# A two-layer hybrid decoder trunk: FFN weights kept as bf16 copies, and a new order around each layer's last chunk

**Profiler page.** How to read it: one execution, slowest core, us unless ns; L and a number is a source line. 1 busy time by engine, 2 the same in 40 slices (tenths; PEclk the granted TensorE clock), 3 DMA queues, 4 the chain that set the end, 5 groups by cost and what they waited for, 6 DMA issues and landing times.

```text
span 2994.0 us, 63528 instructions; the slowest of 8 cores (2963.7 to 2994.0 us)
## 1 busy us (share of the span) xinstructions
PE 2323.3 (78%) x24096; PEld 1496.2 (50%) x24096; DVE 1459.2 (49%) x2866; ACT 1195.7 (40%) x2511; POOL 409.1 (14%) x776
## 2 busy tenths in 40 slices
PE   0666777776776799999896687777778588998888
PEld 0454655565664344444444565566566444444443
DVE  2287677677677232112216666666666532211212
ACT  0355556556554124012215555555665423202211
POOL 1310110110110011111321011011011000111100
PEclk9778988988988999999997898898899799998999
DMA  8954443543533444965993243143233333696731
GB/s 212 207 160 134 153 142 110 159 135 105 165 123 107 107 85 78 201 131 75 183 200 121 61 125 107 54 132 114 74 104 111 85 48 52 141 171 143 140 88 57
DMA packets 173016, 366.94 MB, mean 123 GB/s; under 512 B 16432, under 2 KB 78512, under 8 KB 172720
## 3 DMA queue, kind: packets, MB, share of 16 engines
q0 software_dynamic: 82656, 200.85, 31.7%
q1 hardware_dynamic: 88912, 157.83, 16.6%
q10 hardware_dynamic: 1152, 4.19, 0.4%
HBM read 390.07 MB, written 60.29 MB: 150 GB/s over the span
## 4 chain that ended last, share of the span: by engine, by line
PE 57%; DMA 14%; DVE 10%; issue 9%; ACT 9%; DVEq 0%; POOL 0%; SPq 0%; ACTq 0%; POOLq 0%
PE PS L815 18%; PE PS L465 11%; PE PS L836 6%; DMA w_in_bf<-wbf 3%; PE PS L793 3%; DMA wbf<-w_in_bf 3%; PE PS L860 3%; DMA XN<-xend 2%; PE PS L454 2%; DMA BIG<-ada_w 2%; PE PS L615 2%; PE PS L625 1%; DVE BIG L1395 1%; DMA outT<-XN 1%; ACT HBF L954 1%
## 5 line engine op out<-in xcount | busy, mean ns | idle before, releaser
L815 PE MATMUL PS<-BIG,wbf 128*128 128x512 bf16 x2816 | 633.3, 385 | 35.2 <-DMA BIG<-h 28.5
L465 PE MATMUL PS<-HBF,wbf 128*128 128x256 bf16 x3456 | 453.1, 289 | 55.2 <-DMA wbf<-w_in 26.7
L815 PEld LDWEIGHTS PS<-BIG,wbf 128*128 128x128 bf16 x2816 | 274.2, 99 | 365.5 <-issue 53.0
L1772 DVE TENSOR_TENSOR BIG<-BIG,PS 128x512 bf16<-128x512 f32 x176 | 121.0, 688 | 620.5 <-PE PS L815 494.1
L465 PEld LDWEIGHTS PS<-HBF,wbf 128*128 128x128 bf16 x3456 | 340.6, 103 | 134.0 <-issue 70.1
L1898 POOL DMA_DIRECT2D wbf<-w_in_bf x378 | 202.7, 536 | 1308.3 <-PE PS L465 1229.9
L1281 ACT ACTIVATE BIG<-PS 128x512 f32<-128x512 f32 x176 | 104.8, 596 | 642.1 <-PE PS L815 641.9
L836 PE MATMUL PS<-BIG,wbf 128*128 128x512 bf16 x1056 | 236.7, 386 | 11.0 <-DMA wbf<-wd 10.5
L836 PEld LDWEIGHTS PS<-BIG,wbf 128*128 128x128 bf16 x1056 | 103.6, 99 | 139.6 <-issue 21.7
L793 PE MATMUL PS<-YAB,WOUT 128*128 128x256 bf16 x640 | 103.1, 298 | 66.1 <-DVE XO L1762 41.3
L1783 DVE SCALAR_TENSOR_TENSOR XO<-PS,MOD,XO 128x512 f32<-128x512 f32 x48 | 33.8, 747 | 226.4 <-PE PS L836 226.4
(11 more groups left out here) (261 smaller groups left out, 4513.6 us busy)
## 6 DMA issues: line engine op xcount, KB each, us to landing
wbf<-w_in_bf POOLq DMA_DIRECT2D x378, 256.0 KB, 3.2
BIG<-ada_w SPq DMA_DIRECT2D x88, 512.0 KB, 4.3
wbf<-wg POOLq DMA_DIRECT2D x88, 256.0 KB, 3.9
wbf<-wu POOLq DMA_DIRECT2D x88, 256.0 KB, 4.9
xmid<-XO SPq DMA_DIRECT2D x16, 1024.0 KB, 4.9
wbf<-w_in POOLq DMA_DIRECT2D x54, 256.0 KB, 6.7
w_in_bf<-wbf POOLq DMA_DIRECT2D x54, 256.0 KB, 6.7
wbf<-wd POOLq DMA_DIRECT2D x48, 256.0 KB, 7.7
```

The costliest lines, as they stand in the source:

```text
L465: last = pe.matmul(bk, WBF[n % NWB][:, k, :], HBF[:, k, :], start=k == 0, stop=k == 7)
L815: last = pe.matmul(by256(pb(2 * g + h)), WBF[n % NWB][:, k, :], H2[:, 2 * h:2 * h + 2, k, :], start=k == 0, stop=k == 7)
L1772: dve.tensor_tensor(ACTT[q % NQ][:, v // 2, v % 2 * 512:v % 2 * 512 + 512], SG[v % 2], pb(2 + v % 2), ALU.mult).then_inc(*f_dve.up("a", q, v))
```

**Old kernel.**

- runs, us: 2995.23, 2999.94, 3214.8; median 2999.94
- profiled execution, us: 2995.59; span of its slowest core 2994.0
- spans of the 8 cores, us: 2963.7 to 2994.0
- granted TensorE clock, mean: 0.906 to 0.914 of full speed
- busy: PE, PEld, DVE, ACT, POOL: 78%, 50%, 49%, 40%, 14%
- DMA: GpSimd's queue, SyncE's queue: 31.7%, 16.6% of the 16 engines' span
- HBM read, written: 390.07 MB, 60.29 MB

**Computes.**

```python
h = rmsnorm(x, norm1_g[l]) * (1.0 + sc1) + sh1
p = h @ w_in[l]                      # columns of three head groups
ya = rglru_mixer(...); yb = hgrn2_mixer(...); yc = rwkv7_mixer(...)
y = jnp.concatenate([ya, yb, yc], axis=-1) * mix_beta[l]
x = x + g1 * (y @ w_out[l])
h = rmsnorm(x, norm2_g[l]) * (1.0 + sc2) + sh2
x = x + g2 * ((jax.nn.silu(h @ w_gate) * (h @ w_up)) @ w_down)   # inner width 2816
```

**Modification.** Six things are changed together.

1. Gate, up and down weights are written back as bf16 copies at their first use (`kept` now holds for all first uses), and the second half reads the copies; so does WDR.
2. w_out of layer 0 is loaded behind the first 27 weights, that of layer 1 ahead of the fourth gate weight of its second half.
3. Half of an h2 load (two chunks) goes to XN or to the start of BIG, the other half to H2B; gate/up takes the first three weight pairs along half 0, then along half 1 (`GU`).
4. Beside the first gate/up stands only the scan, over 0.97 of it. `out`, `n2` and `n2b` stand beside the down product, whose results now go to banks 0 to 3; xmid and h2 of the last chunks are stored in between, and XB lies in XN and BIG for the first half.
5. The conditioning rows that ScalarE's queue loads in layer 0's first gate/up go to BIG instead of XN.
6. The final norm beside the last gate/up begins at 0.08 of it.

```diff
-DRAIN = {"scan": (0.0, 0.55), "out": (0.56, 0.72), "n2": (0.57, 0.72), "n2b": (0.76, 0.95)}
+DRAIN1 = {"scan": (0.0, 0.97)}
+DRAIN2 = {"out": (0.0, 0.36), "n2": (0.0, 0.3), "n2b": (0.38, 0.75)}
+LAST = {"fin": (0.08, 1.0)}
...
+GU = [(m, 0) for m in range(3)] + [(m, 1) for m in range(3)] + [(m, h) for m in range(3, NM) for h in range(2)]
...
+    gubf_d = [nc.dram_tensor(f"{g}_bf", [L, NM, 128, 8, 128], BF16, kind="Internal").ap() for g in ("wg", "wu")]
+    wdbf_d = nc.dram_tensor("wd_bf", [L, 8, 128, NM, 128], BF16, kind="Internal").ap()
...
-    H2 = BIG[:, 0:4096].bitcast(BF16).rearrange("p (u k t) -> p u k t", u=4, k=8)
+    H2A = [XN.rearrange("p k t -> p (k t)").bitcast(BF16).rearrange("p (u k t) -> p u k t", u=2, k=8),
+           BIG[:, 0:2048].bitcast(BF16).rearrange("p (u k t) -> p u k t", u=2, k=8)]
+    H2B = BIG[:, 2048:4096].bitcast(BF16).rearrange("p (u k t) -> p u k t", u=2, k=8)
...
-    XB = [XO[i // 2].rearrange("p k t -> p (k t)")[:, i % 2 * TBF:i % 2 * TBF + TBF] for i in range(4)]
+    XB = [[XNF[:, 0:TBF], XNF[:, TBF:2 * TBF], BIG[:, 16384:16384 + TBF], BIG[:, 16384 + TBF:16384 + 2 * TBF]],
+          [XOB[:, i * TBF:(i + 1) * TBF] for i in range(4)]]
...
     def pe_gu(pe, q):
-        for v in range(2 * NM):
-            h = v % 2
+        for v, (m, h) in enumerate(GU):
             if v == 0:
-                pe.wait_ge(*(gu_done(q - 1) if q % NQ else b_act.of("ln", q // NQ * NTB + NTB - 1)))
+                pe.wait_ge(*(f_dve.of("d", q - 1, 7) if q % NQ else b_act.of("ln", q // NQ * NTB + NTB - 1)))
...
     def pe_d(pe, q):
...
                     elif q % NQ == 0:
-                        pe.wait_ge(*o_dve.of(q // NQ * NTB + NTB - 1, 7))
-                        pe.wait_ge(*n_act.of("ln2", q // NQ * NTB + NTB - 1))
+                        pe.wait_ge(*gu_done(q))
...
     def tensor_program(pe):
...
-            weave(DRAIN, scan=pe_scan(pe, s), out=pe_out(pe, s), n2=pe_n2(pe, s - 1), n2b=pe_n2(pe, s), gu=pe_gu(pe, q0))
-            weave(d=pe_d(pe, q0))
+            weave(DRAIN1, scan=pe_scan(pe, s), gu=pe_gu(pe, q0))
+            weave(DRAIN2, d=pe_d(pe, q0), out=pe_out(pe, s), n2=pe_n2(pe, s - 1), n2b=pe_n2(pe, s))
...
-                weave(gu=pe_gu(pe, q0 + 1), fin=pe_fin(pe))
+                weave(LAST, gu=pe_gu(pe, q0 + 1), fin=pe_fin(pe))
...
     def gpsimd_program(pool):
...
+        def first(w):
+            return w[1] % (NTB if w[0] == "in" else NQ) == 0
         def kept(n):
-            return n >= 0 and WORDER[n][0] == "in" and WORDER[n][1] % NTB == 0
+            return n >= 0 and first(WORDER[n])
...
         def put_back(n):
             pool.wait_ge(*loaded(n))
-            pool.dma_start(out=wbf_d[WORDER[n][1] // NTB, WORDER[n][2]], in_=WBF[n % NWB][:]).then_inc(*st_w[n % NWB].up(n))
-        load_wout(0)
+            pool.dma_start(out=copy_of(WORDER[n]), in_=slot(n)).then_inc(*st_w[n % NWB].up(n))
...
+            if not first(w):
+                src = copy_of(w)
...
-            if w[0] == "d" and w[1] % NQ == NQ - 1 and w[2:] == (0, 0):
-                load_wout(w[1] // NQ + 1)
+            if n == NCK:
+                load_wout(0)
+            if w[0] == "g" and w[1] == NQ - 1 and w[2] == 3:
+                load_wout(1)
             if n >= NWB:
                 pool.wait_ge(*last_use(n - NWB))
                 if kept(n - NWB):
                     pool.wait_ge(*st_w[n % NWB].of(n - NWB))
...
     def sync_program(sp):
...
         def x_through_d(q):
...
+                if q % NQ == 0 and f == 2:
+                    store_mid(s)
+                    store_h2(s - 1)
+                if q % NQ == 0 and f == 5:
+                    store_h2(s)
+                    load_h2(q + 1, 1)
...
             s = s0 + NTB - 1
+            sp.wait_ge(*n_act.of("h", s, 7))
+            load_h2(q0, 0)
             sp.wait_ge(*a_dve.of("y", s))
             sp.wait_ge(*b_dve.of("y", s))
-            load_h2(q0)
-            store_h2(s - 1)
-            store_mid(s)
-            store_h2(s)
-            sp.wait_ge(*st_x.of(s))
-            for f in range(4):
-                load_xb(q0, f)
+            load_h2(q0, 1)
+            load_h2(q0 + 1, 0)
             sp.wait_ge(*f_pe.of("u", q0, 2 * NM - 1))
-            load_h2(q0 + 1)
+            if l < L - 1:
+                sp.wait_ge(*ada_dve.of(*ADA_FFN[-1]))
+            for f in range(4):
+                load_xb(q0, f)
             x_through_d(q0)
```

More of the change, by code:

```diff
@@ L343, in emit @@
     NSQF = [NSQ[i].rearrange("p a t -> p (a t)") for i in range(2)]
-    AFSLOT = [XN.rearrange("p k t -> p (k t)")[:, i * D:(i + 1) * D] for i in range(2)]
+    AFSLOT = [BIG[:, 16384 + i * D:16384 + (i + 1) * D] for i in range(2)]
     bones = CST[:, K_BO:K_BO + 128]
@@ L380, in emit @@
     ld_xn, ld_xo, st_x = sig("ld_xn", 16), sig("ld_xo", 16), sig("st_xmid", 16)
-    st_h2, ld_h2 = sig("st_h2", 16), [sig(f"ld_h2_{u}", 16) for u in range(4)]
+    st_h2, ld_h2 = sig("st_h2", 16), [sig(f"ld_h2_{u}", 16) for u in range(4 * NQ)]
     ld_xb, st_xb = [sig(f"ld_xb{i}", 16) for i in range(4)], [sig(f"st_xend{i}", 16) for i in range(4)]
@@ L814, in pe_gu @@
                 for k in range(8):
-                    last = pe.matmul(by256(pb(2 * g + h)), WBF[n % NWB][:, k, :], H2[:, 2 * h:2 * h + 2, k, :], start=k == 0, stop=k == 7)
+                    last = pe.matmul(by256(pb(2 * g + v % 2)), WBF[n % NWB][:, k, :], (H2B if h else H2A[q % NQ])[:, :, k, :], start=k == 0, stop=k == 7)
                 last.then_inc(*f_pe.up(name, q, v))
@@ L835, in pe_d @@
                     for m in range(m0, m1):
-                        last = pe.matmul(pb(4 + f % 2 * 2 + h), WBF[n % NWB][:, m - m0, :], ACTT[q % NQ][:, m, h * 512:h * 512 + 512], start=m == 0, stop=m == NM - 1)
+                        last = pe.matmul(pb(f % 2 * 2 + h + (4 if q % NQ else 0)), WBF[n % NWB][:, m - m0, :], ACTT[q % NQ][:, m, h * 512:h * 512 + 512], start=m == 0, stop=m == NM - 1)
                 last.then_inc(*f_pe.up("d", q, f, i))
@@ L1352, in scalar_program @@
             if l < L - 1:
-                weave(DRAIN, scan=act_scan(act, s), out=act_out(act, s), n2=act_n2(act, s - 1), n2b=act_n2(act, s), gu=act_gu(act, q0), amf=act_amf(act))
+                weave(DRAIN1, scan=act_scan(act, s), gu=act_gu(act, q0), amf=act_amf(act))
             else:
-                weave(DRAIN, scan=act_scan(act, s), out=act_out(act, s), n2=act_n2(act, s - 1), n2b=act_n2(act, s), gu=act_gu(act, q0))
-            weave(d=act_d(act, q0))
+                weave(DRAIN1, scan=act_scan(act, s), gu=act_gu(act, q0))
+            weave(DRAIN2, d=act_d(act, q0), out=act_out(act, s), n2=act_n2(act, s - 1), n2b=act_n2(act, s))
             if l < L - 1:
@@ L1897, in gpsimd_program @@
                     pool.wait_ge(*st_w[n % NWB].of(n - NWB))
-            pool.dma_start(out=dst, in_=src).then_inc(*ld_w[n % NWB].up(n))
+            pool.dma_start(out=slot(n), in_=src).then_inc(*ld_w[n % NWB].up(n))
             if kept(n - 3):
@@ L1935, in store_h2, with load_h2 @@
             sp.dma_start(out=h2_d[s], in_=H2T[:]).then_inc(*st_h2.up(s))
-        def load_h2(q):
-            for u in range(4):
+        def load_h2(q, h):
+            for u in (2 * h, 2 * h + 1):
                 sp.wait_ge(*st_h2.of(q * 4 + u))
-                sp.dma_start(out=H2[:, u], in_=h2_d[q * 4 + u]).then_inc(*ld_h2[u].up(q))
+                sp.dma_start(out=(H2B if h else H2A[q % NQ])[:, u % 2], in_=h2_d[q * 4 + u]).then_inc(*ld_h2[q % NQ * 4 + u].up(q))
         def load_xb(q, f):
             t0 = q % NQ * TBF
-            sp.dma_start(out=XB[f % 4], in_=mid_d[q // NQ][f, :, t0:t0 + TBF]).then_inc(*ld_xb[f % 4].up(q, f))
+            sp.dma_start(out=XB[q % NQ][f % 4], in_=mid_d[q // NQ][f, :, t0:t0 + TBF]).then_inc(*ld_xb[f % 4].up(q, f))
         def x_through_d(q):
```

67 lines of the change are left out of this document (38 added, 29 removed).

**Outcome.** New time over old: 0.9737, so faster.

The changed kernel takes 2917.29 us (median of 4 runs, 2908.69 to 2950.59) against 3002.44 us before (median of 4, with the runs shown at first among them): ratio 0.9737, 95% interval 0.9689 to 0.9785. It is faster, by some 85 us; the forecast of 2934 lies 17 us above it. Executions in which one die showed a lower clock are left out of every ratio here, though not of the medians, and where that left too few of a kernel, no ratio is given.

What follows compares the result with a forecast made beforehand. TensorE was taken to lead (78% of the span), with DMA-bound stretches and waits in some stages. Terms -13 - 24 + 1 + 10 + 5 - 13 - 32 = -66 us gave 2934 us, range 2893 to 2975.

Steps and rivals of the forecast that it cites:

- Output projection and norms into the down product: First down products: 20.0 us of TensorE and 6.4 us of waits move there, waits kept; +1 us for both layers.
- Down weights written back: First down products: DMA fits on average, not evenly; +5 us a layer, +10 us (bounds 0 and +42).
- Rival A: Down stage: DMA stays its bound, at the upper bounds of write-backs and layer 1's w_out; 2973 us, chance 0.2.
- w_out of layer 1: Start of the second gate/up: its 14.6 us of DMA beside XN's load cost +5 us (bounds 0 and +12).
- Scan: First gate/up of both layers: spreading the scan removes two thirds of the operand waits; -24 us (bounds -36 and -12).
- Last gate/up: Last gate/up: faster XN and outT transfers, a later final norm and the clock back; -32 us (bounds -7 and -40).
- Rival B: Last gate/up: the final norm's transfers stay as slow, so that stage gives only -7 us; 2959 us, chance 0.13.
- Start: Startup: without w_out's 8 casts ahead, XN and the first norm come earlier; -13 us (bounds -15 and -5).
- Second down product from bf16: Layer 0's second down product: lower DMA need cuts the 16.9 us of weight waits; -13 us (bounds -17, -6).
- h2 in halves: Start of first gate/up: SyncE's queue holds the first load back, waits stay; 0 us (bounds 0 and -24).
- Rival C: First gate/up: halved h2 does start it early, taking 24 us more; 2910 us, chance 0.1.
- Rival D: Weights read first: load, write-back and six buffers limit the pace, 124 us in place of +10; 3048 us, chance 0.05.

Runs made afterwards that it cites:

- e5: Changed kernel with scan over 0.55 of the first gate/up and output projection and norms beside that gate/up again, write-backs kept: 2966.08 us, ratio 0.9863.
- e4: Changed kernel with the scan again over the first 0.55 of the first gate/up, projection and norms staying beside the down product: 2949.23 us, ratio 0.9813.
- e2: Changed kernel with gate, up and down weights read in f32 both times and not written back, WDR f32 too: 2976.97 us, ratio 0.9867.
- e9: Changed kernel with only the down weights read in f32 both times and not written back, WDR f32: 2942.09 us, one execution, no ratio.
- e1: Changed kernel with w_out of layer 1 loaded ahead of the 13th gate weight of the second half instead of the 4th: 2894.4 us, ratio 0.9598.
- e3: Changed kernel with the final norm beside the last gate/up from its first tick, as before, copies kept: 2917.4 us, ratio 0.9679.
- e8: Changed kernel with w_out of layer 0 loaded ahead of all weights again: 2920.1 us, ratio 0.9719.
- e6: Changed kernel with both h2 halves of the first half issued ahead of the stores and load in SyncE's queue: 2881.33 us, ratio 0.958.

**Why the prediction was right or wrong.**

The direction and the range held, but the sum was -66 where the stages give -85.6, and it was nearer than its terms: two of them missed by some 32 and 13 us on opposite sides, so the sum is in part luck.

- **Output projection and norms into the down product: +1 forecast, -30.6 measured (e5 to e4). This step failed.** "Waits kept, 0" counted ticks between mean and projection and took their number for the time, "much the same". It was not: TensorE's way there is 26.4 us in e4 and 22.3 in e5, and the chain on ScalarE and VectorE, which I had taken to stay, needs 22.6 us instead of 26.8, as no silu stands in it. By these times either alone would leave a wait of under half a us in place of 4.6; no run has one without the other. The waits, 7.1 us a layer, are hidden wholly. The same work also took TensorE 4.0 us less, as the clock no longer falls behind the wait; I had not priced that. So the moved work lengthens the down product by some 14 us (78.63 to 92.85 busy), not by 20.0.
- **Down weights written back: +10 forecast.** In the old order the size is near: e5 against before gives 10.1, the halved loads and stores included, and 7.1 of it are waits for the down weights. In the new order it is 0 (e2, e9). The two terms were added as if independent, +11 together, where e4 against before gives -20.5; yet the moved work lengthens the down product from 80.8 to 92.3 us, and in that time the same transfers fit. I had worked out this longer stage, at 105 us, and let the last fifteen ticks decide. Rival A is out.
- **w_out of layer 1: +5 forecast, +18 measured (e1), above its upper bound of 12.** I priced its 14.6 us of DMA against a wait of 6.7 us that was there; but XN queues with eight casts and lands 16.4 us later, and TensorE has no other work there. The Trainium skill ("DMA: Bandwidth & Descriptors", section Issuing engines are not separate DMA queues) says that DMAs of different issuers run on the same sixteen engines and interleave, so another queue brings no bandwidth; 22.4 us beside the casts and 6.0 without them agree.
- **Scan: -24 forecast, -28.5 measured (e4).** The waits left are 7.3 and 6.2 us, near the third that was forecast. They fell by 23.1 us in all; beside that TensorE's own work in layer 0's gate/up is 3.1 us shorter than in e4 (174.32 against 177.39), at a clock of 0.99 instead of 0.97.
- **Last gate/up: -32 forecast, -37.4 measured.** The pair lands in 12.1 us (14 forecast), no NSQ wait is left, and the clock is 1.00 (0.92 before). Rival B is out: with the casts back (e2) it is there again, 204.2 us. By the packet turns of the Trainium skill ("DMA: Bandwidth & Descriptors", section Queues, rings and completion order) my estimate was 15 to 18 us for the pair; 12.1 and e3's 13.6 lie below it. The estimate had a weight in flight most of the time, while the queue's share fell from 49.7% to 32.8%; no run shows the turns themselves.
- **Start: -13 forecast, -9.3 measured.** The modulation rows land in 5.7 us instead of 9.1, and DMA is no longer full: 0.87 over the first 57 us, where it was 0.97 before. This fits the case named for the lower bound, that the row buffers set part of the pace; no run tests it apart. The 1.5 us given back did not show (e8).
- **Second down product from bf16: -13 forecast, -12.1 measured (e2).** The size came out, with 11.7 of it in the down product, and gate/up gains nothing (172.9 against 173.3), as forecast. The waits did not: 12.4 us of 16.9 are left where the forecast had under 6, as the stretch still has DMA at 0.92, and against before the down product is only 8.1 us shorter (132.7 to 124.6).
- **h2 in halves: 0.** Right, for the reason given: e6 changes nothing but the place in SyncE's queue, and the wait goes. Rival C's mechanism is real, its condition was not met.
- **Rival D, the slot cycle, is out:** in the first gate/up casts of its weights land in 5.0 to 5.8 us and write-backs in 5.2 to 6.0, and no weight wait stands there. This also corrects its reading that the trace agrees on a slow write-back: its 3.9 and 6.9 us come from different stretches. Side by side the two differ little: 6.9 us for write-backs and 6.8 for the casts of w_in at 1440 to 1577 us before, 6.9 and 6.5 in the down product after.

By the path that the experiments give, -9.3 + 10.1 - 30.6 - 28.5 + 18.0 - 12.1 - 37.4 = -89.8; what is left to -85.6 is +5.7 in the two chunk stages, not told from the spread of the cores, and -1.5 in the second half of layer 0.

**What to carry to other kernels.**

Price two edits of one stage together: work moved into a stage that is bound by transfers also brings the time in which the transfers fit. Before you put a block of loads anywhere, ask which load of another queue lands in that stretch and who waits for it; here nine weights later was worth 18 us. To see whether a wait goes, compare two times, that of the waiting engine's way and that of the chain it waits for, and not the number of ticks; both may change with the move. And a buffer that is free early helps only if the load also stands early in its queue: the issuing engine's order decides, as e6 shows.

**What the runs showed of the hardware.**

- DMA at 0.91 over 93 us with TensorE at 92.85 of 93 us: write-backs of 6.9 us and casts of 6.5 us left no wait, while the 80.8 us version at 0.96 waited 4.5 us (e5, core 3).
- One 1 MB load took 22.4 us beside eight casts of another queue, 6.0 us without.
- In the down product after (1165 to 1245 us of each core's own span) TensorE was busy for 77.0 to 80.0 of 80 us on every core, at a granted clock of 0.98 to 1.00.
- Short stands of TensorE came with a lower clock: a mean of 0.79 in the 33 us of the late XN, of which it worked 15.66, and 0.53 in the 5 us behind the 4.6 us wait of e5, while it worked all 5.
- Each ACT_TABLE_LOAD of ScalarE took 1.28 us; from the mean's products to YCC there were four with silu in between (e5) and one without (e4).
